# Attention slots one gate unit sooner, and the first keys loaded ahead of two unit stores

**Trace summary.** How to read it: one execution, slowest core, us unless ns; L and a number is a source line. 1 busy time by engine, 2 the same in 40 slices (tenths; PEclk the granted TensorE clock), 3 DMA queues, 4 the chain that set the end, 5 groups by cost and what they waited for, 6 DMA issues and landing times.

```text
span 1761.0 us, 29821 instructions
## 1 busy us (share of the span) xinstructions
PE 1740.2 (99%) x12458; PEld 1704.2 (97%) x12458; DVE 838.3 (48%) x928; ACT 517.9 (29%) x942; POOL 948.7 (54%) x520
## 2 busy tenths in 40 slices
PE   7999999999999999999999999999999999999998
PEld 7999999999999999999989999999999999999998
DVE  5733322455555154546837787444544444533213
ACT  6533321012010244556102234333333333101003
POOL 3788873323323422223437449987888886355550
PEclk9999999999999999999999999999999999999999
DMA  7333324123133525265724431222222223723212
GB/s 247 120 121 99 122 94 156 34 78 112 52 96 99 174 64 168 89 211 166 194 84 133 144 132 51 93 97 72 78 89 72 72 72 105 267 69 125 63 56 97
DMA packets 165118, 196.51 MB, mean 112 GB/s; under 512 B 7305, under 2 KB 139649, under 8 KB 165033
## 3 DMA queue, kind: packets, MB, share of 16 engines
q1 hardware_dynamic: 137168, 152.72, 26.8%
q10 hardware_dynamic: 27865, 42.56, 7.2%
HBM read 137.27 MB, written 57.99 MB: 111 GB/s over the span
## 4 chain that ended last, share of the span: by engine, by line
PE 93%; DVE 3%; DMA 1%; ACT 1%; issue 0%; SPq 0%; POOL 0%; DVEq 0%; POOLq 0%; ACTq 0%
PE unit_ps L1050 42%; PE pair_ps L1112 36%; PE unit_ps L1498 4%; PE task_banks L1332 2%; PE task_banks L1305 1%; PE task_banks L1318 1%; PE task_banks L1229 1%; PE task_banks L1213 1%; PE task_banks L1206 1%; PE task_banks L1215 1%; DMA x_row<-in_x_prompt 1%; DVE s_lo L2177 0%; PE task_banks L1201 0%; PE task_banks L1186 0%; PE task_banks L1237 0%
## 5 line engine op out<-in xcount | busy, mean ns | idle before, releaser
L1050 PE MATMUL unit_ps<-a_hi,w_part 128*128 128x344 f32 x2592 | 523.3, 327 | 2.0 <-ACT a_hi L1573 1.6
L912 POOL TENSOR_TENSOR w_part<-w_raw,consts 128x1024 fp32r<-128x1024 f32 (+1 forms) x69 | 164.4, 2383 | 588.7 <-PE unit_ps L1050 530.7
L1050 PEld LDWEIGHTS unit_ps<-a_hi,w_part 128*128 128x128 f32 x2592 | 422.1, 188 | 10.9 <-issue 8.0
L1050 PE MATMUL unit_ps<-a_lo,w_part 128*128 128x344 f32 x1296 | 275.3, 321 | 0.7 <-DVE a_lo L2163 0.7
L1112 PE MATMUL pair_ps<-a_hi,slots_a 128*128 128x258 f32 x1536 | 258.1, 283 | 1.6 <-DVE a_lo L2177 1.3
L1050 PEld LDWEIGHTS unit_ps<-a_lo,w_part 128*128 128x128 f32 x1296 | 218.8, 189 | 1.0 <-DVE a_lo L2163 1.0
L1112 PEld LDWEIGHTS pair_ps<-a_hi,slots_a 128*128 128x128 f32 x1536 | 216.1, 190 | 2.1 <-DVE a_lo L2177 1.5
L915 POOL TENSOR_TENSOR w_part<-w_raw,w_part 128x1024 fp32r<-128x1024 f32 (+1 forms) x71 | 193.6, 2726 | 15.0 <-DVE a_lo L2163 9.7
L1602 ACT ACTIVATE snap<-pair_ps 128x516 f32<-128x516 f32 x128 | 77.0, 601 | 216.7 <-PE pair_ps L1112 216.7
L1112 PE MATMUL pair_ps<-a_lo,slots_b 128*128 128x258 f32 x768 | 139.7, 284 | 0.0
L2186 DVE TENSOR_TENSOR h_out<-pair_ps,snap 128x516 f32<-128x516 f32 x64 | 44.4, 694 | 198.7 <-ACT snap L1602 128.4
(11 more groups left out here) (290 smaller groups left out, 3013.3 us busy)
## 6 DMA issues: line engine op xcount, KB each, us to landing
w_raw<-in_w_in SPq DMA_DIRECT2D x38, 512.0 KB, 3.9
h_spill<-h_out SPq DMA_DIRECT2D x11, 1032.0 KB, 5.0
raw_a<-in_w_gate_up SPq DMA_DIRECT2D x11, 1024.0 KB, 6.8
raw_b<-in_w_gate_up SPq DMA_DIRECT2D x11, 1024.0 KB, 5.1
gate_spill<-stage ACTq DMA_DIRECT2D x16, 516.0 KB, 2.8
a_lo<-h_spill SPq DMA_DIRECT2D x15, 516.0 KB, 5.3
w_raw<-in_w_down SPq DMA_DIRECT2D x16, 448.0 KB, 3.6
att_in<-att_spill ACTq DMA_DIRECT2D x3, 2048.0 KB, 7.9
```

The lines of the kernel that those rows point to most:

```text
L912: pool.tensor_tensor(part[:, 0], raw, one, ALU.mult).then_inc(w_high, 1)
L1050: mm = pe.matmul(unit_ps[s][:, n, 0:PIECE], w_part[:, slot, w, k0 + by * k, :], x[:, k, n * PIECE:(n + 1) * PIECE], start=(k == 0 and part ...
```

**Old kernel.**

| what | value |
|---|---|
| device time, median of 3 runs | 1762.29 us (1762.21 to 1763.51) |
| the profiled execution: its own time | 1762.81 us |
| the profiled execution: span of the trace | 1761.0 us |
| TensorE (PE) busy | 1740.2 us, 99% |
| GpSimd (POOL) busy | 948.7 us, 54% |
| VectorE (DVE) busy | 838.3 us, 48% |
| ScalarE (ACT) busy | 517.9 us, 29% |
| chain that ended last, by engine | PE 93%, DVE 3%, DMA 1%, ACT 1% |

**Task.**

```python
proj = hn @ w_in
rq, rk, rv, rg, aq, ak, av, gr, ga = jnp.split(proj, ...)
ro, ret_s1 = _retention(rq, rk, rv, ret_s0)            # then a norm per head
ro = ro * silu(rg)
r_branch = ro @ w_ret_branch
for g, (win, dil) in enumerate(((128, 1), (512, 4), (2048, 16))):
    o, lse = _dilated_group_prompt(qg, kg, vg, slopes[g], win, dil)   # scores, softmax, times values
ao = sum over g of softmax(lse)[g] * o[g]
a_branch = ao @ w_att_branch
merged = sigmoid(gr) * r_branch + sigmoid(ga) * a_branch
x = x + merged @ w_out
x = x + (silu(hn2 @ w_gate) * (hn2 @ w_up)) @ w_down   # hn2: the normed x; then a final norm
```

**Patch.** TensorE's slot numbers are counted from unit 1 of the 14 instead of unit 2, so that slots -2 and -1 fall into unit 0, and the last unit holds no attention. ScalarE's loads of the first group's keys, values and bias, with their waits, move from behind the sixth `spill` to ahead of the fifth. The gate units keep their order and are taken from `stage` at slot numbers that are higher by two; the SiLUs move from slots -2 and -1 to 0 and 1, VectorE's two products with them from slots -2 and 0 to 0 and 2, and the gates that no longer have a slot come behind the loop.

```diff
--- before.py
+++ after.py
@@ -1336,7 +1336,7 @@
             def att_tasks(u):
 
                 def between(k):
-                    s, phase = 2 * (u - 2) + k // 4, k % 4
+                    s, phase = 2 * (u - 1) + k // 4, k % 4
                     if k == KT or s not in SLOTS:
                         return
                     if phase == 0 and s - 1 in TILE_IN:
@@ -1750,33 +1750,35 @@
                 act.wait_ge(unit_free[j % 2], pl.half(j) + 1)
                 act.dma_start(dst, stage[:, j % 2, :]).then_inc(spilled[j % 2], 16)
 
+            def load_keys(g):
+
+                act.dma_start(att_in[:, 0:2].rearrange("p a b t -> p (a b) t"),
+                              att_spill[6 * g:6 * g + 4, :, 0:SEQ].rearrange("a p t -> p a t")).then_inc(att_loaded, 16)
+
+            def load_values(g):
+
+                act.dma_start(att_in[:, 2], att_spill[6 * g + 4:6 * g + 6, :, 0:SEQ].rearrange("a p t -> p a t"))\
+                   .then_inc(att_v_loaded, 16)
+
+            def load_bias(g):
+
+                own = slice(0, 1024) if g < 2 else slice(512, 1024)
+                act.dma_start(bias[:, own], a[f"c_bias{g}"]).then_inc(bias_loaded, 16)
+
+
             for j in range(6):
                 ret_slot(HEADS - 1, j)
+                if j == 4:
+
+                    for b in range(2):
+                        act.wait_ge(task_free[b], T_ATT // 2)
+                    act.wait_ge(s_stored, 16 * HEADS)
+                    act.wait_ge(p_stored, 16 * HEADS)
+                    load_keys(0)
+                    load_values(0)
+                    load_bias(0)
                 spill(Place(U_GROUP2), j, att_spill[12 + j])
 
-            def load_keys(g):
-
-                act.dma_start(att_in[:, 0:2].rearrange("p a b t -> p (a b) t"),
-                              att_spill[6 * g:6 * g + 4, :, 0:SEQ].rearrange("a p t -> p a t")).then_inc(att_loaded, 16)
-
-            def load_values(g):
-
-                act.dma_start(att_in[:, 2], att_spill[6 * g + 4:6 * g + 6, :, 0:SEQ].rearrange("a p t -> p a t"))\
-                   .then_inc(att_v_loaded, 16)
-
-            def load_bias(g):
-
-                own = slice(0, 1024) if g < 2 else slice(512, 1024)
-                act.dma_start(bias[:, own], a[f"c_bias{g}"]).then_inc(bias_loaded, 16)
-
-
-            for b in range(2):
-                act.wait_ge(task_free[b], T_ATT // 2)
-            act.wait_ge(s_stored, 16 * HEADS)
-            act.wait_ge(p_stored, 16 * HEADS)
-            load_keys(0)
-            load_values(0)
-            load_bias(0)
             for x in range(2):
                 act.wait_ge(spilled[x], 16 * 5)
 
@@ -1903,11 +1905,11 @@
                     for j in range(2):
                         gate_out(j, m)
 
-            GATES_AT = {4 * (m - 1): m for m in range(2, KT - 1)}
+            GATES_AT = {4 * (m - 1) + 2: m for m in range(2, KT - 2)}
             for s in SLOTS[:-1]:
                 att_steps(s)
-                if s < 0:
-                    in_place(Place(U_GATE3), s + 2, ACT.Silu)
+                if s in (0, 1):
+                    in_place(Place(U_GATE3), s, ACT.Silu)
 
             def high_part(k):
 
@@ -1916,9 +1918,13 @@
             act.wait_ge(window, TILES)
             act.wait_ge(queries_ready, TILES)
             act.dma_start(s_qkv_t[:], att_spill[0:SPILL_RV, :, SEQ:TOKENS].rearrange("a p t -> p a t")).then_inc(qkv_loaded, 16)
+            rows_out(TILES - 1)
+            for j in range(2):
+                in_place(Place(U_GATES + 8), j, ACT.Sigmoid)
+            for j in range(2):
+                gate_out(j, KT - 2)
             in_place(Place(U_GATES + 10), 0, ACT.Sigmoid)
             gate_out(0, KT - 1)
-            rows_out(TILES - 1)
             for k in range(KT - 1):
                 act.wait_ge(row_read, (KT - 1) + k + 1)
                 high_part(k)
@@ -2459,9 +2465,9 @@
             for s in SLOTS:
                 if s - 1 in TILE_IN:
                     tile_turned(TILE_IN[s - 1])
-                if s % 2 == 0:
-
-                    u = s // 2 + 1
+                if s % 2 == 0 and s >= 0:
+
+                    u = s // 2
                     if u < 2:
                         staged(Place(U_GATE3), u, 16 * 5)
                     else:
@@ -2470,8 +2476,9 @@
                     tile_scores(TILE_IN[s])
                 if s + 1 in TILE_IN:
                     window_queries(TILE_IN[s + 1])
-                if s in (-2, 0):
-                    tail_gate(s // 2 + 1)
+                if s in (0, 2):
+                    tail_gate(s // 2)
+            staged(Place(U_GATES), 10, 16 * 10)
             for k in range(KT - 1):
                 branch_low(k)
             staged(Place(U_GATES), 11, 16 * 10)
```

More of the change, by code:

```diff
@@ L1751, in spill @@
                 act.dma_start(dst, stage[:, j % 2, :]).then_inc(spilled[j % 2], 16)
-            for j in range(6):
-                ret_slot(HEADS - 1, j)
-                spill(Place(U_GROUP2), j, att_spill[12 + j])
             def load_keys(g):
@@ L1770, in load_bias @@
                 act.dma_start(bias[:, own], a[f"c_bias{g}"]).then_inc(bias_loaded, 16)
-            for b in range(2):
-                act.wait_ge(task_free[b], T_ATT // 2)
-            act.wait_ge(s_stored, 16 * HEADS)
-            act.wait_ge(p_stored, 16 * HEADS)
-            load_keys(0)
-            load_values(0)
-            load_bias(0)
+            for j in range(6):
+                ret_slot(HEADS - 1, j)
+                if j == 4:
[6 more added lines that the diff above has]
+                    load_bias(0)
+                spill(Place(U_GROUP2), j, att_spill[12 + j])
             for x in range(2):
```

**Forecast.** The prediction took TensorE to bound the kernel where the change acts. With 0 removed and 0 to 1 us added, it forecast no change: 1762.6 us, range 1759.5 to 1765.5, with chance 0.83 of staying within 0.2%.

**After the run.** The kernel needs nearly the same time, 0.14% more.

| kernel | device time, median | runs |
|---|---|---|
| before | 1762.62 us (1761.39 to 1766.6) | 22 |
| changed | 1765.15 us (1763.68 to 1767.95) | 22 |

The ratio is 1.0014, with a 95% interval of 1.0008 to 1.0020: the change costs about 2.5 us, small but clear of the noise.

What follows compares the result with a forecast made beforehand.

Steps and rivals of the forecast that it cites:

- Nothing to gain on TensorE: Attention slots: none of TensorE's waits lies there, so starting the slots one unit sooner fills no holes; 0 us removed.
- the 1.0 us before the sample scores: TensorE's wait before the sample scores, ended by a product of VectorE; claimed to stay at 1.0 us.
- three waits of TensorE, 3.3 us in all: TensorE from 600 to 1060 us: claimed to wait only three times, 3.3 us in all, never in the attention slots.
- 0 removed: Sum of the savings: the earlier slots were claimed to take 0 us off the kernel's time.
- The moved loads cost nothing: Keys' load ahead of the last two stores: issued by 575 us, landing near 584, wanted at some 587; costs nothing.
- 0 to 1 us added: Both SiLUs, a further 1.28 us table load each, and two gate products among the exponentials: mostly fit slot slack.
- The prediction's way to be slower, 1767 us: SiLU, two table loads and gate product push exponentials past TensorE's turns, about 2 us in each slot; slower: chance 0.09.

**Why the prediction was right, and which term was too small.**

In a slot, half a unit of TensorE's work, ScalarE does the exponentials of one attention tile while TensorE turns (transposes) those of the tile before and multiplies them by its values; VectorE and ScalarE empty the banks of `task_banks` that TensorE needs for the next of these tasks. "The stage" is the time from the end of the retention to the first task of the samples on TensorE.

**Main cause.** The changed kernel is 2.5 us slower (1765.15 us against 1762.62, ratio 1.0014, 1.0008 to 1.0020) because the higher slot numbers put the first product with a SiLU row on VectorE, and two pairs of sigmoids on ScalarE, ahead of work that empties banks for TensorE, which then waits three times. Once, 1.42 us, VectorE stood 2.60 us before a product whose SiLU row was still behind a table load, and so emptied late the banks that the next scores needed. Twice, 0.49 and 0.54 us, ScalarE emptied the value banks late, behind two sigmoids and their two table loads. With the product put one slot later and those gates copied instead of put through the sigmoid, all three waits were gone and the kernel took 1762.39 us, 0.9999 of the time before (0.9990 to 1.0008). That kernel leaves out four rows' sigmoids; it shows the cause and is no remedy.

**Nothing to gain on TensorE: held.** The prediction said that TensorE has no holes in the attention slots to be filled, and that the 1.0 us before the sample scores would stay. Its busy time went from 1740.2 to 1739.4 us, and that wait is 1.0 us after as before. Over 600 to 1060 us the prediction counted three waits of TensorE, 3.3 us in all; the sum is right, but its rows hold four. One thing was missed, for it stands in the waits of the weight loads and not in those of the matmuls: before the change the value turns waited 0.5 us in all behind ScalarE's gates of slots 8 and 16, and the last turn 0.3 us behind the gate of slot 20. The move took both away, and with the three new waits removed the stage is 0.75 us shorter than before. So "0 removed" was 0.75 us too low.

**The moved loads cost nothing: held.** The prediction put the keys' issue before 575 us, their landing near 584 and their use near 587. They were issued at 571.91 us, took 7.9 us, so landed near 579.8, and were used at 588.70. With the loads moved alone the kernel took 1763.23 us, ratio 1.0000 (0.9991 to 1.0009). What a late load would have cost was not tried.

**"0 to 1 us added": the term that was mis-sized.** The stage grew by 2.3 us net, from 255.93 to 258.22 us. With the product later and the gates copied it was 255.18 us, so about 3.0 us were added and 0.75 taken away. Two steps made the term too small. It isn't the number of table loads, of which the prediction counted one more for each SiLU: in the whole execution ScalarE does 30 instead of 29, one more in all. What counts is where the loads stand.

- The SiLUs and their products were taken to fit, in the main, into the slack of their slots. In slot 0 this fails: the SiLU ends at 609.16 us, and the product that waits for it stands in VectorE's order ahead of the copies of the turn. What costs is its place, ahead of ready work: the copies start at 610.34 us instead of some 608.2 (an estimate from the kernel with the product one slot later, where they start at 607.68 us in a trace that runs 0.5 us ahead), about 1.0 us of it in waiting for the SiLU and 1.2 us in the product itself. With the product one slot later the wait was gone and the time 1763.56 us. In the other slot the product found its row ready and VectorE didn't wait. The prediction's way to be slower, 1767 us, named the SiLU, its table loads and the product, but as what pushes the exponentials past TensorE's turns by 2 us in both slots. The wait came in one slot and by another path: no turn was late there, but VectorE's copies behind the product were, and so the scores.
- The sigmoid gates weren't counted at all. They moved by two slots as well, from slots 8 and 16, in which no exponentials run, to slots 10 and 18, where each tile has eight. ScalarE needs 3.1 us for eight exponentials (705.77 to about 708.87 us), and the gates with their two loads take 5.0 us in front of them (700.76 to 705.75 us). Here the exponentials do come late, and behind them the copies that the turns wait for. With copies in place of these sigmoids the kernel took 1763.77 us, and the stage was 1.54 us shorter, more than the 1.0 us that the matmuls' waits show.

**The forecast.** No change was forecast, 1762.6 us with 1759.5 to 1765.5; the median of 1765.15 us lies in it, near its upper end, and within 0.2% of before. The loss is nevertheless clear of the noise, and that it stayed in the range is in part luck: 3.0 us were added where at most 1 was counted, and 0.75 us were saved that were not.

Each table load takes 1.28 us on the trace. The Trainium skill, on its page "ScalarE: Activation LUTs", section "What ACT_TABLE_LOAD costs", gives about 1283 ns for the load, which agrees, and about 1380 ns more for a drain, which this trace doesn't show: the key window ends at 700.74 us, the load runs from 700.76 to 702.04 and the sigmoid starts at 702.05. The Trainium skill, in the section "Table sets: the hidden batching unit" of the page "ScalarE: Activation LUTs", advises doing all calls of one set before the next. Both kernels go against it, and the run with copies shows what two such places cost in the changed one: 1.54 us of the stage.

**What to carry to other kernels.**

When a stage is moved in a kernel of several in-order engines, list everything that is tied to its slot numbers, and set it against what each engine already does in its new slot; an average load of half (ScalarE is busy about 25 of 50 us here) says nothing on that. Ask of an operation that waits for another engine what ready work stands behind it on its own engine: here one line moved by a slot took away the largest of the three waits. And ask where a function that needs another table holds up the least: two pairs of sigmoids cost 0.5 us in slots without exponentials, before, and 1.5 us in slots with eight exponentials for each tile, after.

**What the runs showed of the hardware.**

A copy on ScalarE needed no table load between exponentials: with the gates of slots 10 and 18 copied, four table loads fell away (ScalarE's instructions went from 943 to 939), and the two activations took 2.01 us as against 2.02 for the sigmoids. A wait of TensorE can be larger than the idle time shown before its matmul: before the two late turns the matmuls show 0.49 and 0.54 us, their weight loads 0.75 and 0.80, and the stage became 1.54 us shorter without the sigmoids. The load of the second turn:

```profile
782.99 0.86 PEld L1318 LDWEIGHTS task_banks<-consts,probs 128*128 128x128 f32 x8 [0.80 <-issue]
```
